# Dot products moved to rounds 3 to 8, the second choice over five rounds, one-hot groups from round 9

### What is the reference?

```python
def peer_ffn(h, wq, k1, k2, u_tab, v_tab):
    ...
        q = (xb @ wq).reshape(PEER_BLOCK, PEER_HEADS, 2, PEER_HALF)
        s1 = jnp.einsum('phd,kd->phk', q[:, :, 0], k1).astype(jnp.float32)
        s2 = jnp.einsum('phd,kd->phk', q[:, :, 1], k2).astype(jnp.float32)
        v1, i1 = lax.top_k(s1, PEER_TOPK)
        v2, i2 = lax.top_k(s2, PEER_TOPK)
        ...
        top_s, top_pos = lax.top_k(cand, PEER_TOPK)
        eid = jnp.take_along_axis(cand_id, top_pos, axis=-1)
        g = jax.nn.softmax(top_s, axis=-1)
        ue = u_tab[eid]
        ve = v_tab[eid]
        act = jax.nn.gelu(jnp.einsum('pd,phkd->phk', xb, ue))
        return jnp.einsum('phk,phkd->pd', g.astype(xb.dtype) * act, ve)
```

### Which lines change?

The choice for block 1 ran in rounds 3 to 6, three pieces a round, with two dot products before and two after the small weave; it now runs in rounds 3 to 7 with 4, 8, 8, 7 and 7 dot products, and 12 more in round 8. The exponent of its gates moves from round 5 to 6, the turn of its keys from round 7 to 8, and the memset from ahead of row 22 to ahead of row 36, with 56 key rows instead of 64. One-hot groups go from six a round in rounds 8 to 13 and four in round 14 to seven in rounds 9 to 12 and six in 13 and 14. From round 9 on there are up to 12 dot products a round where there were 13.

```diff
@@ -747,7 +747,7 @@
             nc.scalar.activation(a.keys_t, m.ps[2][:, 0:2 * P].rearrange("p (x k) -> p x k", x=2), ACT.Copy)
 
 
-QUADS_IN = [0] * 8 + [6, 6, 6, 6, 6, 6, 4, 0]
+QUADS_IN = [0] * 9 + [7, 7, 7, 7, 6, 6, 0]
 
 
 def quads_of(r):
@@ -806,7 +806,7 @@
     token = lambda n: FETCHED + QUAD * n
     column = lambda n: P + QUAD * n if n < FEW_QUADS else QUAD * (n - FEW_QUADS)
     tile_of = lambda n: 0 if n < FEW_QUADS else 1
-    TURNS = {3: 0, 7: 1}
+    TURNS = {3: 0, 8: 1}
     fetch = m.fetch[:, 0].rearrange("p r g -> p (r g)").bitcast(U32)
     row_gate = m.fetch[:, 1].rearrange("p r g -> p (r g)")
     dots_of = m.dots[:, 0, 0:FETCHES]
@@ -831,9 +831,9 @@
             for n in range(2 * FETCHES):
                 if n >= ROWS:
                     pool.wait_ge(s.rows_free, n - ROWS + 1)
-                if n == 16 + ROWS:
+                if n == 30 + ROWS:
                     pool.wait_ge(s.keys_copied, 2)
-                    nc.gpsimd.memset(w[:, EACH * 8:KEYS, :], 1.0).then_inc(s.masked, 1)
+                    nc.gpsimd.memset(w[:, EACH * 9:KEYS, :], 1.0).then_inc(s.masked, 1)
                 nc.gpsimd.indirect_dma_start(
                     out=row(n), out_offset=None, in_=u_rows if n < FETCHES else v_rows,
                     in_offset=bass.IndirectOffsetOnAxis(ap=fetch[:, n % FETCHES:n % FETCHES + 1], axis=0),
@@ -1062,21 +1062,21 @@
                 if r == ROUNDS - 2:
                     act.wait_ge(s.rows_free, FETCHES)
                     nc.scalar.activation(dots_of, dots_of, ACT.Gelu_apprx_tanh).then_inc(s.dots_gelu, 1)
-                if r in (1, 5):
-                    gate_exp(r // 5)
+                if r in (1, 6):
+                    gate_exp(r // 6)
                 if r in TURNS:
                     copy_keys(TURNS[r])
                 for n in quads[0:2]:
                     if n + 1 < QUADS:
                         second_hot(n + 1)
                 first_gelu(r)
-                if r == 7:
+                if r == 8:
                     second_hot(0)
                 for n in quads[2:4]:
                     if n + 1 < QUADS:
                         second_hot(n + 1)
                 last_gelu(r)
-                for n in quads[4:6]:
+                for n in quads[4:]:
                     if n + 1 < QUADS:
                         second_hot(n + 1)
             act.wait_ge(s.slot_free, LOADS)
@@ -1123,7 +1123,7 @@
             def weave(dst, ps, r, count):
                 if count > 1:
                     dve.wait_ge(s.woven, count - 1)
-                if r < 8:
+                if r < 9:
                     end = nc.vector.tensor_copy(dst, ps)
                 else:
                     end = nc.vector.tensor_tensor(dst, dst, ps, ALU.mult)
@@ -1180,35 +1180,38 @@
             choose(nc, m, dve, link, 0, 11)
             first_weave(2)
             last_weave(2)
-            for r in range(3, 7):
-                choose(nc, m, dve, link, 1, 3 * (r - 3))
-                dots(2)
+            for r, first, second, before, after in ((3, (0,), (1,), 2, 2), (4, (2,), (3,), 4, 4), (5, (4,), (5,), 4, 4),
+                                                    (6, (6,), (7, 8), 3, 4), (7, (9,), (10, 11), 3, 4)):
+                for piece in first:
+                    choose(nc, m, dve, link, 1, piece)
+                dots(before)
                 few_weave(r)
-                choose(nc, m, dve, link, 1, 3 * (r - 3) + 1)
-                dots(2)
+                for piece in second:
+                    choose(nc, m, dve, link, 1, piece)
                 first_weave(r)
-                choose(nc, m, dve, link, 1, 3 * (r - 3) + 2)
+                dots(after)
                 last_weave(r)
             nc.vector.tensor_scalar(m.layer_base[:], m.layer_base[:], float(EXPERTS), None, ALU.add)
-            few_weave(7)
             dots(4)
-            first_weave(7)
+            few_weave(8)
+            dots(4)
+            first_weave(8)
             first_hot(0)
             dots(4)
-            last_weave(7)
-            for r in range(8, ROUNDS):
+            last_weave(8)
+            for r in range(9, ROUNDS):
                 quads = list(quads_of(r))
                 for n in quads[0:1]:
                     first_hot(n + 1)
                     spread(n)
-                dots(3)
+                dots(2)
                 few_weave(r)
                 if r == ROUNDS - 2:
                     weigh_rows()
                 for n in quads[1:3]:
                     first_hot(n + 1)
                     spread(n)
-                    dots(2)
+                    dots(1)
                 first_weave(r)
                 for n in quads[3:]:
                     if n + 1 < QUADS:
```

### What did one profiled run look like?

One profiled execution on the slowest core, in us unless ns is written; L12 is line 12 of the kernel. 1 busy time (PEld: TensorE's weight loads), 2 busy tenths in 40 slices (PEclk: granted clock), 3 DMA queues, 4 the chain that ended last, 5 costly groups with the idle time before them and its releaser, 6 DMA issues. The chain is left out here.

```text
span 2677.9 us, 29366 instructions
## 1 busy us (share of the span) xinstructions
PE 2297.2 (86%) x11336; PEld 1567.0 (59%) x11336; DVE 1231.5 (46%) x2542; ACT 534.7 (20%) x1200; POOL 524.5 (20%) x523
## 2 busy tenths in 40 slices
PE   2966789889999998976988989999997996568998
PEld 1635577777753334645866777733335864457755
DVE  4354457878654431022087788544412204431042
ACT  1042111156600001052011266300001003200031
POOL 3111101265343320000003455343300000000000
PEclk9957899999999998958999999999998998579967
DMA  7545646899899993103268899899963410034110
GB/s 295 226 169 178 251 180 260 294 385 401 329 397 424 423 387 148 72 12 126 85 236 330 298 392 378 326 424 424 423 274 122 148 63 1 5 122 181 70 63 16
DMA packets 167278, 625.14 MB, mean 233 GB/s; under 512 B 16786, under 2 KB 28690, under 8 KB 134244
## 3 DMA queue, kind: packets, MB, share of 16 engines
q1 hardware_dynamic: 97252, 370.75, 35.9%
q0 software_dynamic: 69120, 251.69, 24.2%
q10 hardware_dynamic: 768, 0.84, 0.1%
HBM read 621.34 MB, written 1.05 MB: 232 GB/s over the span
## 5 line engine op out<-in xcount | busy, mean ns | idle before, releaser
L350 PE MATMUL bank<-h_fm,big 128*128 128x256 f32 x2208 | 500.3, 390 | 70.8 <-PEq L90 70.8
L350 PEld LDWEIGHTS bank<-h_fm,big 128*128 128x128 f32 x2208 | 432.5, 196 | 137.9 <-issue 76.0
L877 PE MATMUL bank<-big,h_fm 128*128 128x256 f32 x2048 | 466.8, 383 | 0.0
L938 PE MATMUL bank<-big 128*128 128x512 f32 x1024 | 456.4, 598 | 0.0
L877 PEld LDWEIGHTS bank<-big,h_fm 128*128 128x128 f32 x2048 | 385.6, 193 | 49.8 <-issue 0.8
L837 POOL DMA_INDIRECT big<-in_peer_u,fetch x192 | 235.4, 1226 | 622.3 <-DMA fetch<-fourth 366.7
L938 PEld LDWEIGHTS bank<-big 128*128 128x128 f32 x1024 | 189.4, 190 | 266.4 <-issue 266.3
L837 POOL DMA_INDIRECT big<-in_peer_v,fetch x192 | 207.5, 1081 | 349.6 <-DVE big L1110 109.0
L389 DVE COPY big<-bank 128x512 f32<-128x512 f32 (+2 forms) x38 | 25.0, 657 | 366.0 <-PE bank L350 278.4
L1098 DVE SCALAR_TENSOR_TENSOR big<-big,h_tok 128x1024 f32<-128x1024 f32 x128 | 152.4, 1223 | 42.0 <-DMA big<-in_peer_u,fetch 37.0
L863 PE MATMUL bank<-big,h_fm 128*32 128x256 f32 x2048 | 129.1, 408 | 16.1 <-DMA big<-in_peer_ut 16.0
(11 more groups left out here) (287 smaller groups left out, 2305.9 us busy)
## 6 DMA issues: line engine op xcount, KB each, us to landing
big<-in_peer_ut SPq DMA_DIRECT2D x128, 1024.0 KB, 7.3
big<-in_peer_v SPq DMA_DIRECT2D x128, 1024.0 KB, 7.7
big<-in_ada_t POOLq DMA_DIRECT2D x96, 512.0 KB, 5.3
big<-in_w_in SPq DMA_DIRECT2D x10, 2048.0 KB, 11.4
big<-in_even_w_in SPq DMA_DIRECT2D x10, 2048.0 KB, 7.7
big<-in_peer_wq SPq DMA_DIRECT2D x8, 2048.0 KB, 11.8
big<-in_odd_w_in SPq DMA_DIRECT2D x8, 2048.0 KB, 8.6
big<-in_w_out SPq DMA_DIRECT2D x4, 2048.0 KB, 9.9
```

What stands on the lines that cost most here:

```text
L350: last = nc.tensor.matmul(m.ps[i % 8][:, h * T:(h + 1) * T], w[:, k, f:f + P], act_in[:, k, :], start=(k == 0), stop=(k == kchunks - 1))
L877: end = nc.tensor.matmul(out, m.h_fm[:, c, P:T], u_slots[(GROUPS * r + g) % SLOTS][:, c, :], start=(c == 0), stop=(c == C - 1), skip_group ...
L938: end = nc.tensor.matmul(m.ps[6 + x][:], w[:, key, 0:P], v_slots[(U_LOADS + n) % SLOTS][:, j, x * BANK:(x + 1) * BANK], start=(key == 0), ...
```

### How long did it take before?

| what | value |
|---|---|
| time, median of 3 runs | 2690.78 us (2682.43 to 2691.86) |
| profiled execution | 2679.65 us, span 2677.9 us |
| granted TensorE clock, mean | 0.902 of full speed |
| TensorE busy | 2297.2 us, 86% |
| VectorE busy | 1231.5 us, 46% |
| ScalarE busy | 534.7 us, 20% |
| GpSimd busy | 524.5 us, 20% |
| fetches of U rows, issues | 192, 235.4 us busy on GpSimd |
| dot products with U rows | 128 + 64, 1223 ns each |

### Did it help?

The edit cost 1.5% of the run time.

The changed kernel takes 2729.01 us (median of 4 runs, 2722.57 to 2734.99), against 2691.19 us for the kernel before, run beside it (2682.43 to 2691.86). The ratio is 1.0148, 95% interval 1.0117 to 1.0179: slower by 38 us. (The ratios in this text are not those of the medians, and can differ from them by about 0.1%.)

What follows compares the result with a forecast made beforehand. The prediction took TensorE to set the pace with unchanged load, so only stalls count: 7 + 8.5 plus 1 to 2 us for the clock, about 16 us a layer, 32 in all, giving 2721 us, range 2698 to 2742.

Steps and rivals of the forecast that it cites:

- the second waits: End of rounds 9 to 12: the seventh group waits for ScalarE's hot rows, 4 x 1.7 = 7 us a layer.
- the longer stall: Before round 9's first hot rows, behind the memset: TensorE stalls 11 us in place of 2.5, adding 8 to 9 us a layer.
- the clock: TensorE runs at a lower clock after the longer idle time, adding 1 to 2 us a layer.
- the growth of the stall behind the exponent: Gate exponent and piece 7, moved from round 5 to 6: about 7 us of stall again, so no gain.
- TensorE sets the pace, and only its stalls count: Round loop of the experts stage: TensorE's load is unchanged, so the change is worth only what its stalls lose or gain.
- that chain: Turned keys to first hot rows: copies 1.6, memset 7.6, fetch 7.9, dots, weaves and hot rows about 9; 26 us against 15.
- The count of work ahead of piece 7: VectorE before piece 7: one more round, about 18.7 us, against 13 more dot products, about 15 us, and weaves, 1.8 us.
- Relief for the DMA engines: Late rounds: moving dots out cuts 13 rows a round to 12, relieving DMA, for which little waits.

### Why was the prediction right in direction and size, and where its steps missed?

The prediction was 2721 us (2698 to 2742) for a kernel of 2691 us; the changed kernel took 2729 us, 1.48% slower. The loss has two main causes, each in both layers: a stall of 12 us of TensorE at the first one-hot group of round 9, and a second wait at the end of rounds 9 to 12, where a seventh group now stands, with a slower clock of TensorE behind it. Taking away the stall alone won back 0.8%, and taking away the second waits alone 0.9%; no run took away exactly these two together.

The sum of the prediction was 7 us for the second waits, 8.5 us for the longer stall and 1 to 2 us for the clock, 16 us a layer. (These terms give 16.5 to 17.5 us, and 2691 + 32 is 2723 and not 2721; both slips are small and lead away from the measured time.) In the profiled pair the 16 rounds of the two layers grew by 29.7 and 22.1 us, 51.8 us together, while the medians differ by 38 us. Against the profiled rows the sum was too small: the clock was taken at 1 to 2 us and the growth of the stall behind the exponent at nothing, and only the second waits were taken 1.8 us too long. So the two main causes were named in advance, and that the time came out as near as 30 against 38 us is in part luck.

TensorE sets the pace, and only its stalls count: right, but not all of it. It also works slower after some stalls, and this term was the one mis-sized most. The prediction allowed 1 to 2 us a layer for a lower clock. The 16 rounds of the first layer grew by 29.7 us, while the three stalls named below grew by 3.1 + 9.7 + 5.2 = 18.0 us and the waits for loads of U ahead of rounds 4 to 6 by 2.6 us, which leaves about 9 us; in the second layer it is 22.1 - 16.2 = 6 us. TensorE's busy time in the 16 rounds shows the same directly: with the same matmuls it went from 347.8 to 356.9 us in the first layer and from 350.7 to 357.3 us in the second.

The seventh group at a round's end: the mechanism was right. ScalarE needs 1.27 + 1.65 = 2.9 us for the hot rows of a group and TensorE 1.1 us to place it, so a third group in a row waits again. I took 1.7 us four times, 7 us a layer; the waits were 1.72, 0.80, 1.72 and 1.00 us. The price was understated. With the seventh group placed behind the next small product, and nothing else changed, the kernel took 2700.04 us, 1.0059 of the kernel before run beside it, instead of 1.0148; rounds 9 to 12 became 13.0 and 15.4 us shorter for 5.2 us of waits (all 16 rounds 10.6 and 14.3 us). In the changed kernel, between 644 and 650 us TensorE was granted 0.68 of its clock, and the small product there took 4.44 us instead of 3.66. This is one of the two main causes of the loss.

The stall at the first group of round 9: predicted 11 us, measured 12.21 and 12.35 us. The way to it was half right. I laid it to the memset, which holds the fetch of row 36. It does, but with the memset put six rows later the stall was still 9.18 us, and the time no better (2724.95 us, ratio 1.0155): the fetched rows then came late by themselves, one of them 15.7 us after its fetch was issued. What makes the stall is the order on VectorE, where dot products with rows that are not yet there stand ahead of the first hot rows. The kernel before had the memset and the late row too, but made its first hot rows at 540.96 us, ahead of the dot product that waited 7.05 us for that row, and TensorE placed the first group without a stall. With two dot products in round 8 instead of twelve, and the memset where the change puts it, the stall was gone (TensorE started the group at 566.97 us without waiting), and the kernel took 2702.21 us, 1.007 of the kernel before. This is the other main cause, of about the same size as the seventh group: 0.8% and 0.9%.

One term in that chain was off in a way that cancelled: I took 7.9 us from the issue of row 36 to its dot; it was 4.3 us, and then row 37 kept VectorE waiting another 5.3 us.

The stall behind the exponent of the gates on ScalarE, which piece 7 of the choice releases: predicted to stay near 7 us; it was 9.89 us, from 6.78, and 10.37 from 8.33 in the second layer. The count of work ahead of piece 7 took 15 us for 13 dot products, which are 15.9 us at 1.22 us each, and left out that VectorE would wait for rows between its dots, 2.57 and 1.92 us in rounds 5 and 6. With the three dot products moved behind the piece the stall was 6.08 us, with no gain in time that could be measured (ratio 1.0177).

Relief for the DMA engines: said to be worth little, and nothing measured speaks against it. In rounds 9 to 12 of the first layer, with 12 rows instead of 13, the DMA share fell from 0.99 to 0.92, and the rounds were longer, not shorter.

With three edits together (the memset six rows later, the seventh group behind the next small product, and the three dot products of round 6 behind piece 7) the kernel took 2683.44 us beside 2683.79 us for the kernel before. So what these edits act on, the stalls and the slower clock behind them, accounts for the loss of 1.48% to within 0.3%. That holds although 7.23 us of the stall at the first group were left: what came back in full was TensorE's busy time in the 16 rounds, to 347.7 and 347.9 us. The parts don't simply add up: the memset and round 6 alone brought nothing measurable, the seventh group alone 0.9%, the three together 1.4%. Why is not shown.

### What carries over to other kernels?

On an engine that works in a fixed order, work that waits for a transfer carries that wait to everything behind it; put what the critical engine needs next ahead of it, and move the transfer's own delays second. When helpers take longer to prepare a piece than the critical engine takes to use it, don't line the pieces up at the end of a round: place the surplus one behind a long stretch of other work. Price a stall on TensorE by the time of the rounds around it, not by its idle time alone.

### What was not expected of the hardware?

Short stalls cost more than their length. At the end of rounds 9 to 12 TensorE waits 2.69 us, places a group, and waits another 0.8 to 1.7 us. At and behind such a pair of waits the granted clock was 0.75 of full speed from 638 to 644 us and 0.68 from 644 to 650 us, a mix of its levels of 1.2 and 2.4 GHz, and the 64 matmuls of the small product took up to 5.75 us instead of 3.66. A single wait of 2.69 us was followed by 3.66 us in some rounds and by 5.35 us in others, of the kernel before too. The Trainium skill, "TensorE: Matmul & The Clock Gate", section "Part 1: The HAM clock gate (the "warmup" mystery)", says that "the default state is throttled, and activity releases the throttle". The rows at the end of round 10 agree: the clock fell with the waits, and behind the slow small product of 4.44 us the granted clock from 650 to 656 us was 1.00 again.

A fetch of one row tile took from 4.3 us (row 36, issued right behind the idle time of its queue) to 15.7 us (row 40, beside four loads of U of 1 MB, in the run with the memset six rows later) until its dot product could start.
